# Deeper buffers and a new order in the projection stage, 61 gate groups among the neighbourhood-attention units, and 32 second-attention slots in the y stage of a hybrid encoder layer

### What is the reference?

```python
def reference(x, norm_mix, w_in, ..., w_up, w_down):   # x: (2, 8192, 1024) float32
    h = rms_norm(x, norm_mix[l])
    q_a, k_a, v_a, q_b, k_b, v_b, g_a, g_b = jnp.split(h @ w_in[l], IN_SPLITS, axis=-1)
    # widths 512, 512, 512, 512, 128, 128, 1024, 1024; heads of 64
    q_a, k_a, q_b, k_b = per-head rms_norm of each
    o_a = neighbourhood_attention(q_a, k_a, v_a, rpb_a[l])      # 8 x 16 window on a grid of width 64
    o_b = sliding_window_attention(q_b, k_b, v_b, sink_b[l], t5_table)   # +-128 tokens, 2 KV heads
    y = sigmoid(g_a) * (o_a @ w_branch_a[l]) + sigmoid(g_b) * (o_b @ w_branch_b[l])
    x = x + y @ w_out[l]
    h = rms_norm(x, norm_ffn[l])
    u = silu(h @ w_gate[l]) * (h @ w_up[l])                     # hidden width 2816
    return x + u @ w_down[l]
```

### What was edited?

Buffers are placed anew, so that more of them fit. In stage 1 the normalised tile `hb` has three buffers instead of two, a tile's loads and statistics are issued further ahead, and the copy of the turned tile moves from ACT to VectorE. k and kvB of a tile are handled as one group of 640 columns, and q_A and q_B of a tile as one group of 1024 columns; the group has one square, one reduce, one power and one normalisation (epsilon sits in an added 65th column of the squares, so the scaling instruction on GpSimd goes). The order is by tile. V of the neighbourhood attention has two buffers, filled again during stage A, whose units are ordered by column block first. 61 gate groups instead of 45 stand between the units. Stage B runs 16 slots, the y stage 32, and the probabilities of a slot have six buffers instead of three. The y weights, and two of the feed-forward weights, are loaded during stage A; the other feed-forward weights are issued piece by piece during the y stage instead of in blocks. The gates read back have six buffers instead of three and the residual tiles four instead of three.

```diff
     def x_stat(e):
         b = e % 4
         W("act", tok_x[e])
-        W("act", hb_free[e % 2])
-        t2 = ev_a2.inc(ACT.activation(out=hb[e % 2][:], in_=xt[b][:], func=AF.Square, accum_out=ssqx[:, e:e + 1]))
+        W("act", hb_free[e % 3])
+        t2 = ev_a2.inc(ACT.activation(out=hb[e % 3][:], in_=xt[b][:], func=AF.Square, accum_out=ssqx[:, e:e + 1]))
         W("pool", t2)
         W("pool", tok_mhalf)
...
         b = e % 4
         W("dve", tok_stat[e])
         W("dve", tok_gvec)
-        tok_a4[e] = ev_a4.inc(DVE.scalar_tensor_tensor(out=hb[e % 2][:], in0=xt[b][:], scalar=rsx[:, e:e + 1],
+        tok_a4[e] = ev_a4.inc(DVE.scalar_tensor_tensor(out=hb[e % 3][:], in0=xt[b][:], scalar=rsx[:, e:e + 1],
                                                        in1=gvec[:], op0=ALU.mult, op1=ALU.mult))
         xt_free[b] = tok_a4[e]
...
-            ins = PE.transpose(out=pT[:, c * 128:(c + 1) * 128], in_=hb[e % 2][:, c * 128:(c + 1) * 128],
+            ins = PE.transpose(out=pT[:, c * 128:(c + 1) * 128], in_=hb[e % 3][:, c * 128:(c + 1) * 128],
                                identity=ident[:])
         tt_ = ev_tx.inc(ins)
-        hb_free[e % 2] = tt_
+        hb_free[e % 3] = tt_
         dst, c0 = hT_of(e)
-        W("act", tt_)
-        tok_hT[e] = ev_a6.inc(ACT.activation(out=dst[:, :, c0:c0 + 128],
-                                             in_=pT.rearrange("p (a t) -> p a t", a=8), func=AF.Copy))
+        W("dve", tt_)
+        tok_hT[e] = ev_a6.inc(DVE.tensor_copy(out=dst[:, :, c0:c0 + 128], in_=pT.rearrange("p (a t) -> p a t", a=8)))
         bank_tok[0] = tok_hT[e]
...
+    def square(r):
+        s, w = r["m"] % 2, r["w"]
+        nh = w // 64
+        pb = bank(r["bk"], 2)[:, 0:w]
+        W("act", r["grp"])
         W("act", sq_free[s])
-        tsq = ev_sq.inc(ACT.activation(out=sq[s][:, 0:wn], in_=pb[:, 0:wn], func=AF.Square))
+        W("act", tok_eps)
+        tsq = ev_sq.inc(ACT.activation(out=sq[s][:, 0:nh, 0:64], in_=pb.rearrange("p (h d) -> p h d", d=64),
+                                       func=AF.Square))
+        s3 = r["m"] % 3
         W("dve", tsq)
-        W("dve", ssq_free[s4])
-        tred = ev_red.inc(DVE.tensor_reduce(out=ssq[s4][:, 0:nh],
-                                            in_=sq[s][:, 0:wn].rearrange("p (h d) -> p h d", d=64),
-                                            axis=AX.X, op=ALU.add))
+        W("dve", ssq_free[s3])
+        tred = ev_red.inc(DVE.tensor_reduce(out=ssq[s3][:, 0:nh], in_=sq[s][:, 0:nh, :], axis=AX.X, op=ALU.add))
         sq_free[s] = tred
         W("pool", tred)
-        W("pool", rstd_free[s4])
-        tp = ev_p.inc(POOL.tensor_scalar(out=rstd[s4][:, 0:nh], in0=ssq[s4][:, 0:nh],
-                                         scalar1=1.0 / 64, scalar2=EPS, op0=ALU.mult, op1=ALU.add))
-        ssq_free[s4] = tp
-        W("pool", tp)
-        tr_ = ev_p.inc(POOL.tensor_tensor(out=rstd[s4][:, 0:nh], in0=rstd[s4][:, 0:nh],
-                                          in1=mhalf[:, 0:nh], op=ALU.pow))
-        return {"e": e, "g": gname, "bk": bk, "m": m, "nh": nh, "wn": wn, "rstd": tr_}
+        W("pool", rstd_free[s3])
+        W("pool", tok_mhalf)
+        r["rstd"] = ev_p.inc(POOL.tensor_tensor(out=rstd[s3][:, 0:nh], in0=ssq[s3][:, 0:nh], in1=mhalf[:, 0:nh],
+                                                op=ALU.pow))
+        ssq_free[s3] = r["rstd"]
...
+    def k_group(e):
+        bk = 1 + 2 * (e % 2)
+        w = 640 if 1 <= e <= 18 else 512
+        W("pe", bank_tok[bk])
+        W("pe", bank_tok[bk + 1])
+        tg = project(e, "kA", bank(bk))
+        if w == 640:
+            tg = project(e, "kvB", bank(bk + 1)[:, 0:256])
+        r = {"e": e, "bk": bk, "w": w, "grp": tg, "m": seq1["m"]}
+        seq1["m"] += 1
+        if w == 640:
+            W("act", tg)
+            tok_VB[e] = ev_vc.inc(ACT.activation(out=VB[:, e - 1, :, 0:64],
+                                                 in_=bank(bk + 1)[:, 128:256].rearrange("p (h d) -> p h d", d=64),
+                                                 func=AF.Copy))
+        square(r)
+        return r
...
+    x_scale(2)
+    v_group(0)
+    kq = []
+    for e in range(NE):
+        if e + 2 < NE:
+            x_tr(e + 2)
+        if e + 4 < NE:
+            x_stat(e + 4)
+        if e + 1 < NE:
+            v_group(e + 1)
+        if len(kq) == 2:
+            k_turn(kq.pop(0))
+        if kq:
+            normalize(kq[-1])
+        if e + 3 < NE:
+            x_scale(e + 3)
+        if e + 6 < NE:
+            x_load(e + 6)
+        kq.append(k_group(e))
+        if e == 6:
             issue_w("qA")
             issue_w("qB")
-        if n == 16:
+        if e == 10:
             tok_tabA = EV("tabA").inc(POOL.dma_start(out=tabAsb[:], in_=tabA), dma=True)
             tok_tabB = EV("tabB").inc(POOL.dma_start(out=tabBsb[:].rearrange("p a b -> p (a b)"), in_=tabB), dma=True)
...
+    end_1a = [kq[-1]["grp"], tok_vst[-1], tok_vst[-2], tok_vst[-3], tok_a4[NE - 1], tok_hT[NE - 1]]
+    tab_it = table_steps()
+    qq = []
+    for tt in range(NT):
+        r = q_group(tt)
+        if kq:
+            if "qn" not in kq[-1]:
+                normalize(kq[-1])
+            k_turn(kq.pop(0))
+        if len(qq) == 2:
+            q_turn(qq.pop(0))
+        if qq:
+            normalize(qq[-1])
+        qq.append(r)
+        if 1 <= tt <= 10:
             next(tab_it, None)
...
-    NGA = 45
+    NGA = 61
...
     for n in range(len(unitsA)):
         while gcount < NGA * (n + 1) // len(unitsA):
             emit_gate(gcount)
             gcount += 1
+        if n in (23, 43):
+            va_free[0 if n == 23 else 1] = (ev_pv, ev_pv.n)
+            va_load(2 if n == 23 else 3)
+        if n == 8:
+            W("pool", end_sq)
+        if n >= 8 and n % 4 == 0 and n < 40:
+            issue_wy((n - 8) // 4)
+        if n in (48, 60):
+            issue_gu(0 if n == 48 else 1)
...
     def step_B(n, b0, bo):
         emit_SB(n, b0, end_A)
-        for rec in [x for x in bq["ot"] if x[0] <= n]:
-            emit_OTB(rec[1])
-        bq["ot"] = [x for x in bq["ot"] if x[0] > n]
-        for k in [x for x in bq["pv"] if x + 2 <= n]:
-            rec = emit_PVB(k, bo)
-            if rec is not None:
-                bq["ot"].append((n + 1, rec))
-        bq["pv"] = [x for x in bq["pv"] if x + 2 > n] + [n]
+        for rec in bq["ot"]:
+            emit_OTB(rec)
+        bq["ot"] = []
+        if n % 3 == 1 and n >= 4:
+            bq["ot"].append(emit_PVB(n // 3 - 1, bo))
...
     W("dve", end_A)
-    NB2 = 24
+    NB2 = 16
     g0 = gcount
     for n in range(NB2):
         step_B(n, 2 * (n % 2), 4)
-        if n < 9:
-            issue_stage3(n)
         while gcount < g0 + (64 - g0) * (n + 1) // NB2:
             emit_gate(gcount)
             gcount += 1
...
-    gl_free = [None] * 3
+    gl_free = [None] * 6
...
-        want = NB2 + (12 * (i + 1) // 20 if i < 20 else 12 + 12 * (i - 19) // 16)
+        want = (16 + 12 * (i + 1) // 8 if i < 8 else 28 + 12 * (i - 7) // 14 if i < 22 else 40 + 8 * (i - 21) // 14)
         while nB < min(want, 48):
             step_B(nB, 0, 2)
             nB += 1
+        if i == 36:
+            flush_B(2)
+            end_B = [tok_oB[15], (ev_pv, ev_pv.n)]
+        if i == 37:
+            W("pool", end_B)
+        if 37 <= i < 51 and i % 2 == 1:
+            issue_gu(2 + (i - 37) // 2)
         if s == ("Y", 3, 7):
             W("pool", tok_ylast)
-            for j in range(9, 21):
+            for j in range(9, 12):
                 issue_gu(j)
-            W("pool", tok_yT[(3, 7)])
-            issue_gu(21)
+        if i > 55 and 12 + (i - 56) < 20:
+            issue_gu(12 + (i - 56))
+    W("pool", yT_free[0])
+    for j in range(20, 22):
+        issue_gu(j)
     tok_xlast = (ev_x2mm, ev_x2mm.n)
...
+    def emit_PVB(t_, bo):
+        W("pe", bank_tok[bo])
+        W("pe", bank_tok[bo + 1])
+        W("pe", [tok_VB[t_ + 1], tok_VB[t_ + 2], tok_VB[t_ + 3], tok_vones])
+        for j in range(3):
+            n = 3 * t_ + j
+            W("pe", tok_mulB[n])
+            for h in range(8):
+                g = h // 4
+                ins = PE.matmul(bank(bo + g)[:, 65 * (h % 4):65 * (h % 4) + 65],
+                                lhsT=PTb[n % 6][:, h * 128:(h + 1) * 128], rhs=VB[:, t_ + j, g, :],
+                                start=(j == 0 and h % 4 == 0), stop=(j == 2 and h % 4 == 3))
         tP = ev_pv.inc(ins)
-        PTb_free[n % 3] = tP
...
```

More of the change, by code:

```diff
@@ L166, in build_program @@
     tabBsb = at("tabBsb", [128, 3, 1024], BF16, 74848)
[L167 to L172, removed]
+    ZA = 80992
+    tabAsb = at("tabAsb", [128, 6 * HS], BF16, ZA)
+    KAT = at("KAT", [128, 4, NE * 128], BF16, ZA + 15360)
+    Z1 = ZA + 35840
+    CB = TOTAL - 5088
     gvec = at("gvec", [128, D], F32, CB)
@@ L236, in build_program @@
[L236 to L244, removed]
+    mhalf = at("mhalf", [128, 16], F32, SM + 128)
+    ssqx = at("ssqx", [128, NE], F32, SM + 192)
```

(246 more changed lines are left out.)

256 lines of the change are left out of this document (51 added, 205 removed).

### What did one profiled run look like?

The page is one execution under the profiler, slowest core; times in us unless marked ns, Lnnn a source line. Parts: engine busy times, 40 slices in busy tenths (PEclk is TensorE's granted clock), DMA queues, the critical chain, the costliest instruction groups (busy, mean ns, idle before and its releaser), DMA issues.

```text
span 1193.0 us, 17086 instructions; the slowest of 8 cores (1184.2 to 1193.0 us)
## 1 busy us (share of the span) xinstructions
PE 995.4 (83%) x5704; PEld 470.7 (39%) x5810; DVE 376.5 (32%) x648; ACT 369.6 (31%) x626; POOL 272.4 (23%) x411
## 2 busy tenths in 40 slices
PE   2565678996999977658767875999999999999998
PEld 1233434443455433223333332444444444444443
DVE  1223323564444432245554531121122112112211
ACT  2344443764666644313332222110011011101110
POOL 1335444884222321232212342100000000000000
PEclk9878888997999988878887987999999999999999
DMA  8636300602332392462324599911200210020002
GB/s 189 157 101 141 90 18 19 180 2 49 77 73 71 79 165 56 92 186 91 124 90 123 183 185 212 179 25 71 71 1 1 81 61 1 1 107 36 1 8 98
DMA packets 46068, 104.14 MB, mean 87 GB/s; under 512 B 5280, under 2 KB 21152, under 8 KB 45216
## 3 DMA queue, kind: packets, MB, share of 16 engines
q1 hardware_dynamic: 35040, 69.88, 18.1%
q0 software_dynamic: 10944, 33.17, 16.8%
HBM read 108.36 MB, written 27.83 MB: 114 GB/s over the span
## 4 chain that ended last, share of the span: by engine, by line
PE 66%; issue 9%; POOL 7%; DMA 7%; DVE 6%; ACT 5%; DVEq 0%; SPq 0%; POOLq 0%; ACTq 0%; another core or an unknown queue 0%
PE ps L1193 13%; PE ps L1196 13%; PE ps L1221 13%; PE ps L752 9%; PE ps L391 5%; POOL rstd L436 5%; PE ps L1040 3%; DMA xt<-xe 3%; DMA gl<-gts 2%; PE ps L1002 2%; PE ps L1007 2%; ACT PRb L797 2%; DVE hb L360 2%; PE ps L370 1%; PE ps L650 1%
## 5 line engine op out<-in xcount | busy, mean ns | idle before, releaser
L1193 PE MATMUL ps<-hT,WGU 128*128 128x512 bf16 x689 | 166.5, 382 | 14.7 <-DVE xt L1048 13.9
L1196 PE MATMUL ps<-hT,WGU 128*128 128x512 bf16 x691 | 165.7, 380 | 0.7
L1201 ACT ACTIVATE sgb<-ps 128x512 f32<-128x512 f32 x88 | 52.5, 597 | 362.1 <-PE ps L1196 362.1
L1221 PE MATMUL ps<-WD,uT 128*128 128x512 bf16 x690 | 151.9, 379 | 0.7
L1205 DVE TENSOR_TENSOR uT<-ps,sgb 128x512 bf16<-128x512 f32 x88 | 60.9, 692 | 247.4 <-ACT sgb L1201 247.4
L752 PE MATMUL ps<-hT,wgr 128*128 128x512 bf16 x484 | 126.2, 403 | 6.3 <-DMA wgr<-w_gt 3.8
L1193 PEld LDWEIGHTS ps<-hT,WGU 128*128 128x128 bf16 x704 | 69.1, 98 | 97.9 <-issue 16.0
L436 POOL TENSOR_TENSOR rstd<-rstd,mhalf 128x8 f32<-128x8 f32 (+1 forms) x70 | 101.1, 1444 | 11.0 <-POOL rstd L432 1.0
L1196 PEld LDWEIGHTS ps<-hT,WGU 128*128 128x128 bf16 x704 | 69.1, 98 | 83.8 <-issue 1.3
L1221 PEld LDWEIGHTS ps<-WD,uT 128*128 128x128 bf16 x704 | 68.8, 98 | 83.1
L370 PE MATMUL ps<-ident,hb 128*128 128x128 bf16 x160 | 17.4, 275 | 77.8 <-DVE hb L360 76.6
(11 more groups left out here) (103 smaller groups left out, 1112.8 us busy)
## 6 DMA issues: line engine op xcount, KB each, us to landing
xt<-xe SPq DMA_DIRECT2D x36, 512.0 KB, 4.6
WGU<-w_gu POOLq DMA_DIRECT2D x22, 512.0 KB, 19.0
gts<-sg SPq DMA_DIRECT2D x64, 128.0 KB, 1.8
gl<-gts SPq DMA_DIRECT2D x32, 256.0 KB, 3.3
out<-xt SPq DMA_DIRECT2D x16, 512.0 KB, 2.7
x2t<-out SPq DMA_DIRECT2D x16, 512.0 KB, 3.3
out<-x2t SPq DMA_DIRECT2D x16, 512.0 KB, 2.6
WD<-w_dn POOLq DMA_DIRECT2D x22, 256.0 KB, 21.7
```

What stands on the lines that cost most here:

```text
L1193: PE.matmul(pG, lhsT=WGU[j][:, 0, c, :], rhs=hT[:, c, u * 512:(u + 1) * 512], start=(c == 0), stop=(c == 7))
L1196: ins = PE.matmul(pU, lhsT=WGU[j][:, 1, c, :], rhs=hT[:, c, u * 512:(u + 1) * 512], start=(c == 0), stop=(c == 7))
L1201: tsl = ev_silu.inc(ACT.activation(out=sgb[s][:], in_=pG, func=AF.Silu))
L1221: ins = PE.matmul(pD[:, c * 512:(c + 1) * 512], lhsT=uT[j][:, i * 128:(i + 1) * 128], rhs=WD[j][:, c * 512:(c + 1) * 512], start=(j == 0), ...
```

### What were the times without the change?

| what | value |
|---|---|
| device time, median of 3 runs | 1194.68 us (1194.02 to 1194.79) |
| the profiled execution's own time | 1194.05 us |
| its span, slowest core (core 4) | 1193.0 us |
| spans of the cores | 1184.2 to 1193.0 us |
| PE / PEld busy | 995.4 us (83%) / 470.7 us (39%) |
| DVE / ACT / POOL busy | 376.5 (32%) / 369.6 (31%) / 272.4 us (23%) |
| chain that ended last, by engine | PE 66%, issue 9%, POOL 7%, DMA 7%, DVE 6%, ACT 5% |
| DMA queues from SP / from POOL | 69.88 MB, 18.1% / 33.17 MB, 16.8% of 16 engines' span |

### What did the forecast say?

Outside the feed-forward stage the prediction took the kernel to be bound by waits between engines, not by one full engine. Its savings, 45 + 26 + 28 + 25 = 124 us, gave about 1070 us, between 1030 and 1110.

### What happened to the run time?

New time over old: 0.9138, so faster.

The changed kernel takes 1091.95 and 1090.05 us, against 1194.35 us before: a ratio of 0.9138 (95% interval 0.9115 to 0.916), about 103 us faster. The profiled execution took 1091.95 us, its slowest core (core 2) 1090.8 us.

A forecast was written before the change was run, and what follows sets the result against it.

The forecast's parts named there:

- Stage 1: From 20 to 200 us: three `hb` buffers, earlier statistics and one power per tile shorten the waits, 45 us saved.
- the q projections: The stretch after the tile turns, where PE is nearly full: no change.
- Stages A and B: Sixteen more gates cost A 28 us; B shrinks from 81 to about 27 us; net 26 us saved.
- Between B and y: Two gate loads of 13.77 and 13.80 us lose the weights queued beside them, buffers double: 28 us saved.
- in the y stage: Eight more slots, about 15 us of work, offset by as much lost in waits: no change.
- The end of y: The 37 us before the feed-forward stage shrink to about 12 by spread loads and deeper buffers: 25 us saved.

### Why was the prediction right, and where its reasons were not?

**The outcome and its main cause.** The prediction was 1070 us, in a range of 1030 to 1110, and 1091 us was measured: 103 us saved of the 124 forecast. The main cause is the order of steps in stage 1. Before, each tile of x was scaled directly ahead of its turn (the transposing matmuls on PE) in program order, and PE stood through the scale and what queued ahead of it. With the scale, and the statistics that it needs, issued one tile earlier and nothing else changed, the kernel before takes 1143 us, 51 us less, and its first gate starts at 235.6 us, where the whole change has it (236.0; 285.5 before). With the old order put back in the changed kernel, all else as changed, it took 1157 us, 66 us more.

**Stage 1, forecast 45 us, measured 49.5.** The size was right, partly by luck; the reasons were one of three. The prediction credited a third `hb` buffer, earlier statistics and one power per tile instead of two, and did not name the place of the scale. The run on the kernel before kept two buffers and both powers and got it all by moving scale and statistics ahead. This does not show that the merged groups cost or save nothing; it shows that they weren't needed. A smaller slip: the prediction put all 76.6 us of the turn's waits for the scaled tile between 20 and 200 us, where 59.4 lie. That the q projections would not change was right (76 us before, 79 after).

**Stages A and B, forecast 26 us, measured 23.9, by another cause.** The prediction let sixteen gates cost 28 us in A and stage B shrink to 27 us by losing those gates and eight slots. Both happened: A is 27 us longer, B took about 30 us up to its last gate. But with 45 gates and 24 slots put back in the changed kernel it took 1076 to 1088 us, no slower than with the move, and A and B together were about as short (187 us from the first gate to the last, against 182). The step that failed is the attribution. What the prediction did not price at all was the second attention's values, multiplied for three slots at once out of six buffers instead of slot by slot out of three: with that undone besides, stage B went from 60 to 78 us, the stretch from the last gate to the feed-forward stage lost another 19 us, and the kernel took 1124 us, some 40 us more. That, not the moved gates, is the second largest source, as measured with the gates and slots where they were before.

**Between B and y, forecast 28 us, and in the y stage, forecast nothing: together 30 us measured.** The mechanism of the first was right: the loads of the gates waited beside a block of feed-forward weights. With only the six weight loads moved away in the kernel before, the gate loads fell from 10.5 to 3.6 us and the kernel took 20 us less; the doubled gate buffers weren't needed for that. In the changed kernel the gain shows elsewhere than forecast, since more slots of the second attention now stand there: from the last gate to the first output projection it takes 8 us less (44.9 to 36.8), and from there to the last branch projection 22 us less (149.1 to 127.1). The prediction had taken it that eight more slots would cost the y stage as much work as it lost in waits; it left out that the waits of the old second attention would go (with that attention put back, and the old gates and slots, this part took 149.0 us, against 124.9 with the new one).

**The end of y, forecast 25 us, measured nothing.** This step failed, and it is the shortfall: the time from the last branch projection (Y) to the first feed-forward matmul went from 41.4 to 42.6 us. The prediction took it that spread loads and deeper buffers would cut the last 37 us to 12. But 12 us is less than PE's own busy time there (17.6 us in the profile before), and the loads stayed in the very stretch in which x is stored and the last residual tiles are fetched: the queue that carries the weights moved 4.60 MB between the last Y and the feed-forward stage before and 4.41 MB after. DMA is at 0.96 from 560 to 625 us (0.98 in that place before), a store takes 15.0 us (13.7 before), and a residual tile's load, behind which the next store stands in SP's program order, waits for the store that frees its buffer. With ten of the 22 weights left out of the changed kernel, the feed-forward stage starts 18.8 us earlier and the kernel takes about 15 us less. The weight loads beside the stores were the limit, and the change hardly moves them away from there.

**The sum.** 51 us (order), about 40 (grouping) and 20 (weights between B and y) make 111 us; 103 were measured. The moved gates and slots may have lost some of it (5 us by the traces, 9 by the times, whose intervals overlap), which is not settled. The parts were measured on two kernels, so they need not add up exactly; but the changed kernel with the old gates, slots and second attention, 1124 us, is what the order and the weights leave of 1194 us (1123).

**Still open.** What the copy on VectorE, the third `hb` buffer and the merged groups are each worth was not tried; nor were earlier statistics with the scale left at its turn, the moved gates and slots with the old second attention (where they might have gained something), moving the last weight loads into the feed-forward stage, or taking the residual loads out of the stores' way in SP's order.

### What carries over to other kernels?

Where an engine that runs in program order waits for a producer, look first at where the producer's instruction stands: issuing it one step earlier gave half of this gain with no new buffer. Before transfers are spread out, read the DMA share of the stretch that is to take them: here it was 0.98 before the change and 0.96 after it, and the spreading gained nothing there. Before a wait is forecast away, read how long the waiting engine is busy in that stretch. And when several edits land in one stage, undo each alone before the gain is put down to the one that names the change.

### What did the runs show of the hardware?

A power of 128x10 numbers on GpSimd took 1.96 us in the changed kernel and 2.81 us (medians 1962 and 2808 ns) where the scale had been put back ahead of the turn. There it mostly started while VectorE ran the scale of `hb`, which reads two tiles; in the changed kernel it never did. First the changed kernel, then the other, in order of time:

```profile
55.59 1.96 POOL L434 TENSOR_TENSOR rstd<-ssq,mhalf 128x10 f32<-128x10 f32 x1 [1.53 <-ACT hb L353]
...
58.46 1.28 DVE L366 SCALAR_TENSOR_TENSOR hb<-xt,rsx,gvec 128x1024 bf16<-128x1024 f32 x1
```

```profile
110.00 1.27 DVE L366 SCALAR_TENSOR_TENSOR hb<-xt,rsx,gvec 128x1024 bf16<-128x1024 f32 x1
110.29 2.82 POOL L434 TENSOR_TENSOR rstd<-ssq,mhalf 128x10 f32<-128x10 f32 x1 [5.35 <-ACT hb L353]
```

The Trainium skill (GPSIMD Engine Reference, Specifications) states that GpSimd shares its memory interfaces with VectorE and contends with instructions that read two inputs from there. The two durations agree with it; no run isolated it. Within the trace with the scale put back, the 15 powers that started 0.2 to 0.3 us into a scale took 2.81 to 2.87 us, the two with no scale beside them 1.96, and one that started within 0.01 us of a scale's start also 1.96. What counts seems to be which of the two starts first: in the trace of the kernel before, the three powers of 128x2 that started just after a scale took 1.78 us, the other 15 took 0.70, three of which were still running when a scale began.

The granted clock after a wait cost time too. In the changed kernel the first eight feed-forward matmuls took 3.57 us at a granted clock of 0.50 (1.2 GHz), right after PE had stood for 12.56 us; eight such matmuls in the stretch from 640 to 760 us, at a granted clock of 1.00 (2.4 GHz), took 1.73 us. So waits cost more than their own length: with the scale put back ahead of the turn, the same matmuls up to the first gate kept PE busy for 203.5 us instead of 178.9, at a mean granted clock of 0.87 instead of 0.93.
